# The convolution tiles of a first projection moved between the cached values, with one pool of page slots, in a two-layer hybrid decoder step

**Profile.** How to read it: one execution, slowest core, us unless ns; L and a number is a source line. 1 busy time by engine, 2 the same in 40 slices (tenths; PEclk the granted TensorE clock), 3 DMA queues, 4 the chain that set the end, 5 groups by cost and what they waited for, 6 DMA issues and landing times.

```text
span 1091.0 us, 21748 instructions
## 1 busy us (share of the span) xinstructions
PE 1029.8 (94%) x8763; PEld 944.9 (87%) x8763; DVE 705.0 (65%) x1296; ACT 503.4 (46%) x902; POOL 54.4 (5%) x99
## 2 busy tenths in 40 slices
PE   9999999888889999999989999899999799999996
PEld 8998888534479999999879999788889699999995
DVE  5634668655449566643498997788974775666343
ACT  5322434232455344343458665564764543444341
POOL 8000400000000000000000000022000000000000
PEclk8989999979899999999989999899999899999998
DMA  9628999999963555455525556189035255544511
GB/s 306 184 86 262 316 348 349 345 348 349 349 193 116 160 179 164 146 164 163 185 77 155 156 179 169 40 255 346 21 126 165 85 176 161 182 160 139 181 30 43
DMA packets 193154, 206.17 MB, mean 189 GB/s; under 512 B 7225, under 2 KB 185614, under 8 KB 193003
## 3 DMA queue, kind: packets, MB, share of 16 engines
q1 hardware_dynamic: 174046, 178.65, 51.8%
q10 hardware_dynamic: 15232, 14.68, 4.2%
q0 software_dynamic: 3776, 11.45, 3.3%
HBM read 192.59 MB, written 12.17 MB: 188 GB/s over the span
## 4 chain that ended last, share of the span: by engine, by line
PE 85%; DVE 7%; SPq 3%; ACT 2%; DMA 1%; issue 1%; ACTq 1%; POOL 0%; DVEq 0%
PE acc L840 21%; PE acc L842 21%; PE acc L841 21%; PE trb L933 3%; PE scb L954 3%; SPq L613 3%; PE acc L933 2%; PE scb L811 1%; PE acc L1215 1%; PE trb L1202 1%; DVE RR L1823 1%; PE scb L1066 1%; DVE X L2232 1%; DVE Y L2231 1%; DMA ring<-in_l_w_out_dram 1%
## 5 line engine op out<-in xcount | busy, mean ns | idle before, releaser
L840 PE MATMUL acc<-HX,WHL 128*128 128x288 f32 x928 | 279.9, 302 | 15.2 <-DVE HX L1835 10.8
L841 PE MATMUL acc<-HX,WHL 128*128 128x288 f32 x928 | 276.5, 298 | 0.0
L842 PE MATMUL acc<-HX,WHL 128*128 128x288 f32 x928 | 276.0, 297 | 0.0
L1420 ACT ACTIVATE WHL<-ring 128x1024 fp32r<-128x1024 f32 (+1 forms) x140 | 138.8, 1040 | 198.3 <-PE acc L842 198.2
L1846 DVE TENSOR_TENSOR WHL<-ring,WHL 128x1024 fp32r<-128x1024 f32 (+1 forms) x140 | 163.3, 1207 | 68.7 <-ACT WHL L1420 68.6
L840 PEld LDWEIGHTS acc<-HX,WHL 128*128 128x128 f32 x928 | 177.3, 191 | 18.8 <-issue 13.9
L841 PEld LDWEIGHTS acc<-HX,WHL 128*128 128x128 f32 x928 | 178.8, 193 | 0.2
L842 PEld LDWEIGHTS acc<-HX,WHL 128*128 128x128 f32 x928 | 178.5, 192 | 0.0
L1420 ACT ACTIVATE W<-ring 128x1024 fp32r<-128x1024 f32 x84 | 82.7, 1032 | 130.4 <-PE acc L842 130.4
L1846 DVE TENSOR_TENSOR W<-ring,W 128x1024 fp32r<-128x1024 f32 x84 | 97.1, 1197 | 54.1 <-ACT W L1420 54.0
L840 PE MATMUL acc<-HX,W 128*128 128x288 f32 x352 | 105.3, 299 | 6.2 <-DVE HX L1835 5.7
(11 more groups left out here) (416 smaller groups left out, 1891.2 us busy)
## 6 DMA issues: line engine op xcount, KB each, us to landing
ring<-in_l_w_in_dram SPq DMA_DIRECT2D x32, 1024.0 KB, 5.4
ring<-in_l_ffn_gate_dram SPq DMA_DIRECT2D x22, 1024.0 KB, 5.4
ring<-in_l_ffn_up_dram SPq DMA_DIRECT2D x22, 1024.0 KB, 5.3
ring<-in_l_ffn_down_dram SPq DMA_DIRECT2D x16, 1024.0 KB, 5.1
Z<-in_cache_k_dram SPq DMA_DIRECT2D x52, 256.0 KB, 7.7
ring<-in_cache_k_dram SPq DMA_DIRECT2D x52, 256.0 KB, 7.6
Z<-in_cache_v_dram SPq DMA_DIRECT2D x48, 256.0 KB, 7.8
ring<-in_cache_v_dram SPq DMA_DIRECT2D x48, 256.0 KB, 6.4
```

Of the source, the lines that this page charges most:

```text
L840: pe.matmul(out, w[:, 0, at:at + P], part_at(k, 0), start=(k == 0), stop=False)
L841: pe.matmul(out, w[:, 0, at:at + P], part_at(k, 1), start=False, stop=False)
L842: last = pe.matmul(out, w[:, 1, at:at + P], part_at(k, 0), start=False, stop=(k == kdim - 1))
L1420: act.activation(split_weights(i)[:, 0, half], ring[:, slot_of(u), half], ACT.Copy).then_inc(w_hi, 1)
```

**Timings so far.**

| | before |
|---|---|
| median of 3 executions | 1095.24 us |
| profiled execution | 1092.7 us, span 1091.0 us |
| PE (TensorE matmul) busy | 1029.8 us, 94% of the span |
| DVE (VectorE) busy | 705.0 us, 65% |
| ACT (ScalarE) busy | 503.4 us, 46% |
| moved by DMA | 206.17 MB, mean 189 GB/s |
| matmuls of the split products in the chain that ended last (L840, L841, L842) | 63% of the span |

**Reference program.**

```python
gate_b, gate_c, u, q, k, v = split(rmsnorm(x) @ w_in)      # w_in: 1024 x 3072, six parts of 512 columns
conv_out, new_hist = causal_dwconv(gate_c * u, conv_hist, conv_w)
y_a = gate_b * conv_out                                     # convolution mixer
y_b = attend(q, k, v)                                       # 8 heads of 64
x = x + rmsnorm(concat(y_a, y_b) @ w_out)
x = x + rmsnorm((silu(h @ w_gate) * (h @ w_up)) @ w_down)   # h = rmsnorm(x)
# attend, prompt: causal softmax attention within 256 tokens
# attend, sample: 2048 cached tokens per sequence in 16 pages (32 MB of keys, 32 MB of values for the 8 sequences);
#   per query the 3 best of 8 blocks of 256 tokens by the mean of their keys, and the new tokens
```

**Patch.**

- The first projection makes only the 12 tiles of q, k and v. The 12 tiles of the convolution are made one at a time while the values are worked through (conv_tile): one before the first sequence, one inside it, and two in each of the next five, the first of the two behind the second group of values ("split first in each sequence": their weights are split ahead of the other work of ScalarE and VectorE for that sequence).
- Their six weight units don't go through the ring, but one after another through a staging buffer WST of 1 MB, loaded by GpSimd's queue; a seventh load brings the first unit of the output projection there.
- The cached pages use one pool of six slots of 1 MB, one in Z and five in the ring, in the order of the groups, in place of two buffers of four.
- The prompt's heads are taken in pairs, whose products are issued alternately to different row groups or column groups of TensorE; the product of the new tokens' values is cut into four that go to the four column groups.
- The last sequence's output is turned inside the output projection, ahead of its fifth inner slice (mixed).

The diff, cut to its core:

```diff
...
-    in0_units = column_units(l0_w_in, MQ * P, (M_IN0 - MQ) // 2) + column_units(l0_w_in, 0, MQ // 2)
+    M_QKV = M_IN0 - MQ
+    in0_units = column_units(l0_w_in, MQ * P, M_QKV // 2)
+
+    CONV_TILES = list(range(CA, MQ)) + list(range(CA))
+    N_CONV = len(CONV_TILES)
+    conv_units = column_units(l0_w_in, CA * P, CA) + column_units(l0_w_in, 0, CA // 2)
...
+        SLOT = H * J4 * DH
+        AT_W = [CC * NT + 4 * SLOT, HX_SIZE]
         AT_HX0 = AT_W[0] + W_SIZE
+        AT_WCZ = CC * NT
...
-        kv = a.take(KVS, H, J4, DH)
-
-        kv2 = Area(ring[:, :, :].rearrange("p r n -> p (r n)")).take(KVS, H, J4, DH)
+        KOUT = Area(Z, AT_WCZ).take(3, H * DH)
+        a.take(2 * KD * P)
+        WST = a.take(KD, UC)
+        in_z = a.take(H, J4, DH)
+        in_ring = Area(ring[:, :, :].rearrange("p r n -> p (r n)")).take(R, H, J4, DH)
+        POOL = [in_z] + [in_ring[:, i, :, :, :] for i in list(range(1, R)) + [0]]
+        NPL = len(POOL)
...
-        ACC_MIX = M_IN0
-        ACC_OUT0 = ACC_MIX + GA + 2 * H + NB
+        ACC_MIX = M_QKV
+        ACC_OUT0 = ACC_MIX + N_CONV + GA + 3 * H // 2 + NB - 1
+
+        def acc_bank(n):
+            return acc[(n if n < ACC_MIX else n + 2) % 4]
...
+            if i == N_OUT0:
+                return WST[:, :, :].rearrange("p k n -> p (k n)"), (cw_in, 16 * (len(conv_units) + 1))
...
+                for s in range(KVS):
+                    p = b * KVS + s + (0 if cache is cache_k else N_SLOT)
+                    if p == 0:
+                        sp.wait_ge(tr_full, TR_PAR)
+                    elif p < NPL:
+                        sp.wait_ge(*lo[last_in0(p % R)][1])
+                    elif p < N_SLOT + NPL:
+                        sp.wait_ge(tr_full, TR_K + J4 * (p - NPL + 1))
+                    else:
+                        sp.wait_ge(v_used, p - NPL - N_SLOT + 1)
                     for g in range(J4):
-                        if (b < 2 or g != ACT_K) if cache is cache_k else (s, g) not in ACT_PAGES:
-                            dst, src, arrived = load_page(cache, b, page[J4 * s + g], s, g)
-                            sp.dma_start(dst, src).then_inc(arrived, 16)
+                        if (p < NPL or g != ACT_K) if cache is cache_k else (s, g) not in ACT_PAGES:
+                            dst, src, landed = load_page(cache, p, page[J4 * s + g], g)
+                            sp.dma_start(dst, src).then_inc(landed, 16)
...
-            load_sequence(cache_k, 0, lambda s: None)
-            load_sequence(cache_k, 1, lambda s: sp.wait_ge(*lo[last_in0(s)][1]), order=sorted(range(KVS), key=last_in0))
-            for b in range(2, NB):
-                load_sequence(cache_k, b, lambda s: sp.wait_ge(tr_full, TR_K + J4 * ((b - 2) * KVS + s + 1)))
-            for b in range(2):
-                load_sequence(cache_v, b, lambda s: sp.wait_ge(tr_full, TR_K + J4 * ((NB - 2 + b) * KVS + s + 1)))
-            for b in range(2, NB):
-                load_sequence(cache_v, b, lambda s: sp.wait_ge(v_used, (b - 2) * KVS + s + 1))
+            for cache in (cache_k, cache_v):
+                for b in range(NB):
+                    load_sequence(cache, b)
...
+            for i, (src, _) in enumerate(conv_units):
+                if i:
+                    pool.wait_ge(cw_lo, 2 * i)
+                pool.dma_start(WST, src).then_inc(cw_in, 16)
+            pool.wait_ge(cw_lo, N_CONV)
+            pool.dma_start(WST, first_out0[0]).then_inc(cw_in, 16)
...
-            project(N_IN0, M_IN0, KD, HX0, hx_ready(0), after=after_first, amid=input_squares)
+            project(N_IN0, M_QKV, KD, HX0, hx_ready(0), after=after_first, amid=input_squares)
...
+            def prompt_scores(i):
+
+                banks = [acc_open(), acc_open()]
+                for first, until in ((0, P), (P, 3 * P)):
+                    for r in range(2):
+                        rows = slice(r * DH, (r + 1) * DH)
+                        q = BIG[rows, MQ + i, 0:P] if first == 0 else BIG[rows, MQ + i, P:2 * P]
+                        last = pe.matmul(banks[r][:, first:until], q, BIG[rows, MK + i, 0:until - first], start=True, stop=True)
+                        if first:
+                            last.then_inc(acc_full, 1)
...
+            def prompt_values(i):
+                for h in (2 * i, 2 * i + 1):
+                    n = TR_P["prompt", h]
+                    pe.wait_ge(tr_act if n % 2 == 0 else tr_dve, n // 2 + 1)
                 bank = acc_open()
-                pe.matmul(bank[:, 0:P], q[:, 0:P], k[:, 0:P], start=True, stop=True)
-                pe.matmul(bank[:, P:3 * P], q[:, P:2 * P], k[:, 0:2 * P], start=True, stop=True).then_inc(acc_full, 1)
-
-            def prompt_turn(h):
-                pe.wait_ge(pp_made, h + 1)
-                bank = tr_open(TR_P["prompt", h])
-                for i in range(3):
-                    last = pe.transpose(bank[:, i * P:(i + 1) * P], SP[:, h % 2, i * P:(i + 1) * P], ident[:, :])
-                last.then_inc(tr_full, 1)
-
-            def prompt_values(h):
-                n = TR_P["prompt", h]
-                pe.wait_ge(tr_act if n % 2 == 0 else tr_dve, n // 2 + 1)
-                rows = slice((h % 2) * DH, (h % 2 + 1) * DH)
-                cols = slice(h * DH, (h + 1) * DH)
-                bank = acc_open()
-                marks["pv", h] = n_acc[0]
-                pe.matmul(bank[rows, 0:P], VTOK[:, 0, cols], PT[:, h % 2, 0:P], start=True, stop=True)
-                pe.matmul(bank[rows, P:2 * P], VTOK[:, 0, cols], PT[:, h % 2, P:2 * P], start=True, stop=False)
-                pe.matmul(bank[rows, P:2 * P], VTOK[:, 1, cols], PT[:, h % 2, 2 * P:3 * P], start=False,
-                          stop=True).then_inc(acc_full, 1)
+                marks["pv", i] = n_acc[0]
+                for first, t, at in ((0, 0, 0), (P, 0, P), (P, 1, 2 * P)):
+                    for r in range(2):
+                        rows = slice(r * DH, (r + 1) * DH)
+                        last = pe.matmul(bank[rows, first:first + P], VTOK[:, t, (2 * i + r) * DH:(2 * i + r + 1) * DH],
+                                         PT[:, r, at:at + P], start=(at == first), stop=(at != P))
+                last.then_inc(acc_full, 1)
...
+            def conv_tile(j):
+
+                pe.wait_ge(cw_lo, j + 1)
+                bank, w = acc_open(), WC[j % 2]
+                for k in range(KD):
+                    at = slice(k * P, (k + 1) * P)
+                    pe.matmul(bank[:, 0:NT], w[:, 0, at], HX0[:, k, 0, :], start=(k == 0), stop=False)
+                    pe.matmul(bank[:, 0:NT], w[:, 0, at], HX0[:, k, 1, :], start=False, stop=False)
+                    last = pe.matmul(bank[:, 0:NT], w[:, 1, at], HX0[:, k, 0, :], start=False, stop=(k == KD - 1))
+                marks["conv", j] = n_acc[0]
+                last.then_inc(acc_full, 1)
...
                     last = pe.matmul(bank[j * QT:(j + 1) * QT, :], S[:, b, s, j * QT:(j + 1) * QT],
-                                     held[:, s, :, j, :],
-                                     start=(s == 0), stop=(s == KVS - 1 and j != 0))
+                                     POOL[(N_SLOT + b * KVS + s) % NPL][:, :, j, :],
+                                     start=(s == 0), stop=False)
                     if j == J4 - 1:
                         last.then_inc(v_used, 1)
+                        if s == 1 and max(2 * b, 1) < N_CONV:
+                            conv_tile(max(2 * b, 1))
                 if b % NH == 0:
                     pe.wait_ge(d_step, (b // NH + 1) * D_STEPS)
-                pe.matmul(bank[0:QT, :], POWN[:, b * QT:(b + 1) * QT], VTOK[:, 2, :],
-                          start=False, stop=True).then_inc(o_full, 1)
+                for j in range(J4):
+                    cols = slice(j * P, (j + 1) * P)
+                    last = pe.matmul(bank[j * QT:(j + 1) * QT, cols], POWN[:, b * QT:(b + 1) * QT], VTOK[:, 2, cols],
+                                     start=False, stop=True)
+                last.then_inc(o_full, 1)
+                if b and 2 * b + 1 < N_CONV:
+                    conv_tile(2 * b + 1)
...
+            conv_tile(0)
+            pe.wait_ge(ga_free, GA)
+            pe.wait_ge(d_step, D_STEPS + 1)
             turn_sample(0)
             turn_sample(1)
-            pe.wait_ge(ga_free, GA)
-            gate(1)
             for b in range(NB):
                 if 1 <= b < NB - 1:
                     turn_sample(b + 1)
-                if b and b < NB - 1:
-                    prompt_step(b)
-                if b == NB - 2:
-                    prompt_step(b + 1)
+                prompt_step(b)
+                if b == 0:
+                    gate(1)
+                if b == 1:
+                    return_max(1)
+                if b == 3:
+                    denominators(1)
+                    turn_own(1)
                 if b == NB - 1:
-                    prompt_step(b + 1)
-                    prompt_step(b + 2)
                     turn_values(b - 1)
```

(248 more changed lines are left out.)

159 lines of the change are left out of this document (64 added, 95 removed).

**Forecast.** Cached pages bound keys and values before; after the change TensorE was to end the values stage near 270, 274 with waits, DMA done near 263. Output projection start 293 minus 274, plus a warmer clock: 20 us less, 1075 us, range 1062 to 1090.

**After the run.** The edit saved 1.6% of the run time.

The kernel takes 1076.38 us (median of 4 executions, 1075.24 to 1078.34) where the kernel before takes 1095.69 us (4 executions): a ratio of 0.9836, 95% interval 0.9813 to 0.9858. The change is 19.3 us faster by these medians, 18.0 us (1.6%) by the ratio.

The account below looks back on a forecast made before the run.

Parts of the forecast that it names:

- The chance of 0.84: Whole kernel: chance given to a faster kernel, beside 0.07 for the same and 0.09 for slower.
- Keys 37 us sooner: Keys stage: without the 12 convolution tiles in the projection, it starts and ends about 37 us sooner, near 167 us.
- DMA done near 263 us: Values stage: the 32 MB left after the keys take 96 us at 349 GB/s, so loading ends near 263 us.
- TensorE needs 103 us and ends the stage: Values stage: some 82 us of old work plus 37 for the tiles, less about 6 and 10: 103 us, ending near 270.
- 16 us at which the forecast priced the two: Values stage: TensorE saves about 6 us of the own-token product and 10 of the paired heads' products.
- The weights no longer wait 8.9 us: Start of the output projection: it no longer waits 8.9 us for its weights.
- Staging costs a few us: Values stage: six slots and a single staging buffer cost a few us of waits, moving its end to 274.
- The rival of the prediction: Values stage: staging holds TensorE up 7 us in each of six sequences, ending near 312 us, kernel about 1114; slower 0.09.
- A little for a warmer clock: Whole kernel: a warmer clock adds a little to the gain of about 19 us, making it 20 us.

**Why the prediction was right in its number, and wrong in what ends the stage.**

The forecast was 1075 us (1062 to 1090); 1076.4 us were measured. The main cause of the gain: the change fills DMA time that was idle before 110 us, and from there to the output projection DMA moves 342 to 349 GB/s in both kernels, its full rate or close to it, so that the bytes that are left set the end. By 110 us it has moved 28.8 MB instead of 22.9 MB, which is 17 us at the full rate. The output projection begins after 86 MB in both kernels, at 274.0 us instead of 293.1. The other 2 us are DMA's rate while the keys (the stage of the cached keys) are worked through, 342 GB/s before and 349 after. With the early page loads alone put off until the projection's end, 12.4 of the 19.3 us were lost again, and 4.4 MB fewer had moved by 110 us, worth 12.6 us. What the shorter projection and the pool of six slots each give was not separated.

That the number held is partly luck. The forecast let TensorE end the values stage (the products with the cached values) at 274 us, with DMA done at 263; in fact DMA ended near 271, within 3 us of the TensorE term. The chance of 0.84 for a faster kernel fits the forecast only if any gain clear of noise counts as faster: the forecast is 1.8%, the ratio measured 1.6%.

Point by point:

- **Keys 37 us sooner.** Right, and a little more: they end at 162.8 us instead of 203.8, 41 us sooner, as the projection ends 42 us sooner (59.4 instead of 101.7 us).
- **DMA done near 263 us.** This term failed in size. The sum took 32 MB and 96 us from the keys' end; the last values landed at 271.6 us, 109 us after it, 13 us more than the sum had (8 us by the clock, since the keys ended 4 us sooner than forecast). At 348 GB/s the 109 us carry 37.9 MB, against 33.5 MB in the sum (32 units of 1.049 MB). Most of the excess is pages: the sum took all six slots, 24 pages, to be full of values when the keys ended, but only 9 pages had landed and 18 had been issued. The 15 pages are 3.9 MB. The rest fits the output projection's next weights, three 1 MB loads issued from 264.8 us on.
- **TensorE needs 103 us and ends the stage.** The second half of this step failed: DMA ends the stage. Leaving out 21 of the 24 products of each convolution tile, by an estimate of 0.13 us each some 33 us of TensorE, changed nothing that can be measured (1077.5 us). Issuing the two heads of a pair one after the other again and not cutting the product of the new tokens' values changed nothing either (1075.8 us), but that put back only some 6 of the 16 us at which the forecast priced the two; what taking two heads at a time saves is not shown. TensorE is not far off all the same: with 4.6 MB fewer to load, worth 13 us of DMA, the kernel gained only 7.9 us, in the middle of the stage DMA fell to 293 GB/s, and the output projection began at 267.6 us. That is 105 us after the keys, so 103 us for TensorE was about right.
- **The weights no longer wait 8.9 us.** Read too high. The load of the output projection's weights has 8.9 us in the chain of the kernel before, but values were landing until 288 us meanwhile; TensorE waited 2.25 us for the weights. The forecast did not add the 8.9 us as a term of its own, so the sum did not suffer.
- **Staging costs a few us.** TensorE waited 2.6 us in all for split convolution weights. The rival of the prediction, a chain of staging that holds TensorE up for 7 us per sequence (1114 us), did not come about: the output projection began at 274.0 us, not at 312.
- **A little for a warmer clock.** Not shown. The granted clock of the values stage is 0.97 instead of 0.89, but DMA bounds that stage. From the start of the output projection to its normalisation the profiled executions take 30.0 us before (293.1 to 323.1) and 32.2 us after (274.0 to 306.2): TensorE stops in mid-projection for the last sequence's output, and then runs for 3.5 us at little more than half the pace. In the four runs with one part of the change altered it is 30.6 to 32.2 us, so part of the 2.2 us varies from one execution to another. From the start of the output projection to the end of the span it is 797.9 us before and 801.5 us after.

TensorE's busy time misleads here: it is 24.2 of 25 us from 200 to 225 us in the changed kernel, and yet 33 us of its work could go unnoticed. The Trainium skill, page Perfetto Trace Analysis, section Identifying the Most-Contended Engine, says that the busy share of matmuls is not a good measure of how close TensorE is to its roofline, and names the weight loads' busy share as one to use instead. The trace agrees that the second tells more here: the weight loads are busy for 17.0 of those 25 us, and for 62.7 of the 111 us of the values stage.

The convolution units were moved to GpSimd's queue, and the total stayed at 348 GB/s. The Trainium skill, page DMA: Bandwidth & Descriptors, section Issuing engines are not separate DMA queues, says that all issuers share the same 16 DMA engines and interleave. The runs agree: with 4.6 MB fewer to load on that queue, the last cached values, which other queues load, landed at 265.3 us instead of 271.6.

**What to carry to other kernels.**

Where a long stretch runs at DMA's full rate, count the bytes that must have landed by its end and compare when DMA starts to be full: the gain of the reordering here was the idle DMA time that it filled, 5.9 MB or 17 us, and not the compute that it moved. The work moved into that stretch was free on the compute engine, which had room, but its weights were not: with seven eighths of five of the six convolution units not loaded, the kernel was 7.9 us faster. A load that ends the chain may hide an engine that was busy until just before, so read what the engine itself waited for.

**What was unexpected of the hardware.**

- Six weight units through a third issuing queue did not change the full rate: 345 GB/s before, 348 after, mostly in packets under 2 KB.
- TensorE's clock fell shortly after the work had become dense. After the values stage, in which it waited for pages (16.7 of 25 us busy from 250 to 275 us, granted clock 0.86), the products of the output projection took 0.14 us each until 280.8 us, with a stop for the last sequence's output (2.06 of 3.38 us busy from 277.4 us on), and then 0.24 us until 284.3 us (granted clock 0.52 in these 3.5 us). Rows of the chain (start us, us, what):

```profile
275.99 0.14 PE acc L880
...
281.42 0.24 PE acc L879
...
284.43 0.14 PE acc L880
```

- With most convolution products left out, the mean granted clock from 225 to 250 us was 0.64, so TensorE ran mostly at the lower of its two levels (1.2 and 2.4 GHz), and the kernel took the same time: in this stretch the clock costs nothing either.
